# Writing the experts' up-projection biases into PSUM with ScalarE in place of matrix products

## The chip, the cores and the metric

The kernel runs on one core of a Trainium2 chip. The metric is the device time of one execution in microseconds, as the median of several runs. The engines are named as in the profile: PE is the matrix engine (PEld its weight loads), DVE the vector engine, ACT the scalar engine (ScalarE), POOL the general engine, SP the engine that only issues transfers. PSUM is the memory into which PE accumulates; it has 8 banks of 128 partitions x 512 floats of 32 bits.

## The reference

The program is three transformer blocks of different kinds, one after the other, on 512 tokens of width 1024. The change lies in the last of them, in its mixture of experts. A router picks 4 of 32 experts for each token; the tokens of an expert are put into blocks of 128, and each block is computed with its expert's weights:

```python
def clamped_swiglu(g, u):
    g = jnp.minimum(g, SWIGLU_LIMIT)
    u = jnp.clip(u, -SWIGLU_LIMIT, SWIGLU_LIMIT)
    return g * jax.nn.sigmoid(SWIGLU_ALPHA * g) * (u + 1)

# one block of tokens xs, of expert e: w1 is 1024 x 2048, b1 has 2048 values
hid = xs @ w1[e] + b1[e]
y = clamped_swiglu(hid[:, :1024], hid[:, 1024:]) @ w2[e] + b2[e]
```

The subject is the term b1[e]: one row of 2048 values that is added to each of the block's 128 token rows. b2 is added in a later stage.

## The kernel before, in words

The stage "experts" loops over up to 47 blocks of 128 tokens; 32 are filled with these inputs. The body of the loop holds two blocks, called the even and the odd one here; one run of the body is one pass. An engine that reaches the top of the body may need to load its function table again, which ACT does once for its copies (L3006) and once for Silu (L3017).

Each block has four up units. A unit is one PSUM bank of 128 tokens x 512 columns, 256 of the gate half and 256 of the linear half; units use banks 0 and 1 in turn (`unit_bank(u)` is bank u % 2). Then come two down banks (2 and 3) of 512 outputs each. The weights of a block are 12 halves of 1 MB (h = 0 to 7 up, 8 to 11 down), loaded by SP into a ring that holds a whole block (L2815): a half of the next block is loaded as soon as PE has consumed the same half of the block before.

Products are made exact to nearly 32 bits by splitting each operand into a leading and a rest part and adding three products (`three_passes`, L495 to L497). So each weight half passes through three engines: ACT casts it to its leading part (`mask`, L3006, into a ring of 4 buffers), DVE subtracts that to get the rest (`split_half`, a call of L489), and PE runs 4 x 3 matmuls of 128x512 on it. Semaphores tie them: `masked`, `split`, `consumed`.

After a unit DVE clips its linear half (`clip`, L3084), ACT takes Silu of its gate half (`open_unit`, L3017), DVE multiplies (`multiply_gate`, L3091), PE transposes the product (`turn_product`, L2943), ACT writes the leading part of the hidden values (`mask_hidden`, L3021) and DVE the rest (`split_hidden`, L3097). Each block also turns the gathered token rows of the next block (`turn_x` L2934, `keep_x` L3010, `split_x`), and at its end ACT copies the two down banks out (`store`, L3028) and issues their transfers (L3030).

The order of operations on each engine is written out by hand. On ACT it is: casts 3, 4, Silu 0, casts 5, 6, Silu 1, casts 7, 8, Silu 2, hidden 0 and 1, casts 9, 10, Silu 3, the turned rows, cast 11, hidden 2, cast 0 of the next block, hidden 3, cast 1, store 0, cast 2, store 1 (L3032 to L3055). On DVE: splits 2 and 3, clip 0, split 4, product 0, split 5, clip 1, split 6, product 1, split 7, clip 2, split 8, hidden 0 and 1, product 2, split 9, clip 3, split 10, product 3, hidden 2, splits 11 and 0, hidden 3, the turned rows, split 1 (L3100 to L3124).

The biases go the way of a product: the routing stage adds 1 to the linear half of b1, splits it into leading and rest rows (L2644, L2729) and stores both in HBM. SP loads 8 rows for each block (L2880, 16 KB). PE opens each up unit with one product (L2960) of these rows with a constant matrix `pick`, which has ones in the two rows of the unit and so adds leading and rest to every token; it has start=True and so clears the bank. PE waits for it until the clip and the Silu of the unit that had the bank before are done. `pick` and the zeroed `bias` tile are made at the start of the stage by POOL (L2911, L2913) and DVE (L3132).

Of the kernel before, what the change touches and what calls it, by code (L numbers as in the profile page):

```python
# [8 lines left out]
F32 = mybir.dt.float32  # L9
# [7 lines left out]
P = 128  # L17
# [474 lines left out]
def three_passes(pe, out, left, right, start, stop):  # L492

    (lh, ll), (rh, rl) = left, right
    pe.matmul(out, lh, rh, start=start, stop=False)  # L495
    pe.matmul(out, lh, rl, start=False, stop=False)  # L496
    return pe.matmul(out, ll, rh, start=False, stop=stop)  # L497
# [2073 lines left out]
def route(k, inputs, rows, bias_parts, residual, gate, dest, row_of, block_expert, gate_by_expert, x_rows, index, first_gathered,  # L2571
# [12 lines left out]
    with k.stage("route") as (sb, sem):  # L2584
        part_sums, by_token, zero = sb("part_sums", [P, T]), sb("by_token", [P, TT, D]), sb("zero", [1, D])
        b1_leading, b1_rest = sb("b1_leading", [P, BANK], F32R), sb("b1_rest", [P, BANK], F32R)
# [14 lines left out]
        turned, copied, cleared, b1_raised, b1_masked, b1_split = (sem(x) for x in (  # L2601
            "rows_turned", "rows_copied", "zero_cleared", "b1_linear_raised", "b1_masked", "b1_split"))
# [8 lines left out]
        with nc.Block() as block:  # L2611
            @block.sync
            def _(sp):
# [11 lines left out]
                sp.wait_ge(stored, 16 * 3)  # L2625
# [12 lines left out]
            def _(act):  # L2638
# [84 lines left out]
            def _(dve):  # L2723
# [4 lines left out]
                dve.wait_ge(b1_masked, 1)  # L2728
                rest_bits(dve, b1_rest[:, :], inputs.b1[:, :], b1_leading[:, :]).then_inc(b1_split, 1)  # L2729
# [88 lines left out]
def experts(k, rows, row_of, block_expert, bias_parts, results, x_rows, index, first_gathered, weights):  # L2818
# [7 lines left out]
    with k.stage("experts") as (sb, sem):  # L2826
# [4 lines left out]
        bias, pick = sb("bias", [P, 2, BANK], F32R), sb("pick", [P, UNITS, P], F32R)  # L2831
# [14 lines left out]
        passed, picked, cleared, zeroed = (sem(x) for x in ("waits_passed", "pick_ready", "zero_cleared", "empty_blocks_zeroed"))  # L2846
# [29 lines left out]
        with nc.Block() as block:  # L2876
            @block.sync
            def _(sp):
                def load_bias(s, expert):
                    sp.dma_start(bias[0:2 * UNITS, s, :].bitcast(F32),  # L2880
                                 bias_parts[bass.ds(expert, 1), :, :].rearrange("a r n -> r (a n)")).then_inc(bias_landed[s], 16)
# [47 lines left out]
            def _(pe):  # L2929
# [17 lines left out]
                def body(i, s, b):  # L2947
                    def passes(h, out, left, first, count):

                        high, low = (x.rearrange("p (k n) -> p k n", n=BANK) for x in (leading[h % LEADING], rest_half(h)))  # L2950
                        for kk in range(first, first + count):
                            n, up = kk % (KD // 2), h < 2 * UNITS
                            last = three_passes(pe, out, (left.leading[:, kk, :], left.rest[:, kk, :]), (high[:, n, :], low[:, n, :]),
                                                not up and kk == 0, kk == KD - 1)
# [403 lines left out]
```

## Time and profile before

| | |
|---|---|
| median of 3 runs | 3746.68 us (3740.35 to 3748.68) |
| the profiled execution | 3746.37 us, its span 3744.4 us |
| granted clock over the span | 0.927 of full speed |
| busy over the span | PE 3345.1 us, DVE 2304.6, ACT 1549.0, POOL 128.2 |
| DMA over the span | 651.20 MB, mean 174 GB/s |
| experts stage | from about 2481 us to about 3680 us of the span |

The profile records one execution. A busy time is the sum of an engine's instruction times; PE's records overlap each other, as its matmuls are pipelined. In a timeline a row has the start in us from the span's start, the duration in us, the engine, the line, the operation, what it writes and reads, the shapes and the count of merged instructions; in brackets stands how long the engine sat idle before it and what ended that.

### The profile page before, as it was taken

Reading aid. Unit: us, or ns where it says so; the run is one execution under the profiler, and the core shown is the slowest. Engines: PE = TensorE matmul, PEld = TensorE weight load, DVE = VectorE, ACT = ScalarE, POOL = GpSimd, SP = SyncE. Lnnn points to the kernel's source line nnn. Section 1 sums busy time; section 2 is a strip of 40 time slices with the busy share of each in tenths; the row PEclk is TensorE's granted clock in tenths of the full one; section 3 lists DMA queues with packets and bytes.
Section 4 is the critical chain, followed back from the end, with each engine's and each line's share of the span. In section 5 each row is a group of like instructions: output and inputs, shape, how many; then the busy total and the mean of one; then the engine's idle time right before and its main releaser. Section 6 shows DMA issues by size and latency. Waiting matters only on the chain. (4 is left out here: it accounts for less than half of the span.)

```text
span 3744.4 us, 46688 instructions
## 1 busy us (share of the span) xinstructions
PE 3345.1 (89%) x16502; PEld 2578.1 (69%) x16502; DVE 2304.6 (62%) x2928; ACT 1549.0 (41%) x1932; POOL 128.2 (3%) x112
## 2 busy tenths in 40 slices
PE   7887998999968878899987977869999999999996
PEld 5655886875437567788765754757777777777774
DVE  4375665347522365445454384468888888888886
ACT  1262332010033531110123143257777777777772
POOL 0000000000000000000000000010000000000001
PEclk8888999999979888699988988979999999999997
DMA  5401222231202000122355201069999999999997
GB/s 161 154 25 46 90 92 89 100 90 73 85 24 68 1 1 1 35 100 93 100 214 184 79 1 43 27 264 420 367 374 357 375 364 374 355 377 364 373 355 265
DMA packets 182932, 651.20 MB, mean 174 GB/s; under 512 B 14057, under 2 KB 95849, under 8 KB 125986
## 3 DMA queue, kind: packets, MB, share of 16 engines
q1 hardware_dynamic: 165922, 603.72, 43.8%
q0 software_dynamic: 7056, 25.69, 1.9%
q10 hardware_dynamic: 9840, 20.23, 1.4%
q8 instruction: 76, 1.25, 0.1%
q14 instruction: 38, 0.31, 0.0%
HBM read 615.99 MB, written 36.23 MB: 174 GB/s over the span
## 5 line engine op out<-in xcount | busy, mean ns | idle before, releaser
L489 DVE TENSOR_TENSOR experts_rest<-experts_weights,experts_leading 128x2048 fp32r<-128x2048 f32 x386 | 879.0, 2284 | 134.0 <-ACT experts_leading L3006 134.0
L3006 ACT CAST experts_leading<-experts_weights 128x2048 fp32r<-128x2048 f32 x387 | 725.3, 1904 | 52.7 <-ACT experts_y L3028 32.3
L495 PE MATMUL psum<-experts_leading,experts_xT_leading 128*128 128x512 f32 x1024 | 405.4, 396 | 8.0 <-DVE experts_rest L489 8.0
L496 PE MATMUL psum<-experts_rest,experts_xT_leading 128*128 128x512 f32 x1024 | 404.0, 394 | 0.0
L497 PE MATMUL psum<-experts_leading,experts_xT_rest 128*128 128x512 f32 x1024 | 402.5, 393 | 0.0
L495 PEld LDWEIGHTS psum<-experts_leading,experts_xT_leading 128*128 128x128 f32 x1024 | 192.4, 188 | 64.8 <-DVE experts_rest L489 22.0
L495 PE MATMUL psum<-experts_leading,experts_hidden_leading 128*128 128x512 f32 x512 | 211.8, 414 | 15.0 <-DVE experts_hidden_rest L3097 15.0
L497 PEld LDWEIGHTS psum<-experts_leading,experts_xT_rest 128*128 128x128 f32 x1024 | 192.6, 188 | 43.4
L496 PEld LDWEIGHTS psum<-experts_rest,experts_xT_leading 128*128 128x128 f32 x1024 | 192.7, 188 | 43.1
L496 PE MATMUL psum<-experts_rest,experts_hidden_leading 128*128 128x512 f32 x512 | 201.4, 393 | 0.0
L497 PE MATMUL psum<-experts_leading,experts_hidden_rest 128*128 128x512 f32 x512 | 201.0, 392 | 0.0
L495 PE MATMUL psum<-ff_up_source_leading,ff_up_leading 128*128 128x512 f32 x352 | 140.6, 399 | 10.0 <-DVE ff_up_source_rest L489 10.0
L497 PE MATMUL psum<-ff_up_source_leading,ff_up_rest 128*128 128x512 f32 x352 | 139.0, 395 | 0.0
L496 PE MATMUL psum<-ff_up_source_rest,ff_up_leading 128*128 128x512 f32 x352 | 138.5, 394 | 0.0
L495 PEld LDWEIGHTS psum<-experts_leading,experts_hidden_leading 128*128 128x128 f32 x512 | 96.1, 188 | 44.7 <-DVE experts_rest L489 28.0
L497 PEld LDWEIGHTS psum<-experts_leading,experts_hidden_rest 128*128 128x128 f32 x512 | 96.2, 188 | 22.2
L495 PE MATMUL psum<-erge_gate_source_leading,merge_leading 128*128 128x512 f32 x256 | 101.3, 396 | 9.7 <-DVE merge_gate_source_rest L489 7.5
L1519 ACT ACTIVATE merge_gate<-psum,parameters 128x512 f32<-128x512 f32 x32 | 22.1, 690 | 207.2 <-PE psum L497 207.1
L496 PEld LDWEIGHTS psum<-experts_rest,experts_hidden_leading 128*128 128x128 f32 x512 | 96.6, 189 | 16.2
L496 PE MATMUL psum<-merge_gate_source_rest,merge_leading 128*128 128x512 f32 x256 | 100.7, 393 | 0.0
L497 PE MATMUL psum<-erge_gate_source_leading,merge_rest 128*128 128x512 f32 x256 | 100.6, 393 | 0.0
L3017 ACT ACTIVATE experts_silu<-psum 128x256 f32<-128x256 f32 x128 | 49.2, 385 | 123.3 <-DVE experts_lin L3084 123.1
(753 smaller groups left out, 6813.1 us busy)
## 6 DMA issues: line engine op xcount, KB each, us to landing
experts_weights<-in_w_up SPq DMA_DIRECT2D x259, 1024.0 KB, 7.4
experts_weights<-in_w_down SPq DMA_DIRECT2D x128, 1024.0 KB, 7.6
ada_unit<-in_w_ada SPq DMA_DIRECT2D x12, 2048.0 KB, 18.1
expert_rows<-experts_y ACTq DMA_DIRECT2D x64, 256.0 KB, 7.8
merge_first<-in_w_merge SPq DMA_DIRECT2D x16, 768.0 KB, 4.4
merge_weights<-in_w_merge SPq DMA_DIRECT2D x16, 768.0 KB, 4.2
ff_up_first<-in_w_up SPq DMA_DIRECT2D x11, 1024.0 KB, 4.8
ff_up_weights<-in_w_up SPq DMA_DIRECT2D x11, 1024.0 KB, 4.7
```

Of the source, the lines that this page charges most:

```text
L489: return dve.tensor_tensor(out, src, leading.bitcast(F32), ALU.subtract)
L495: pe.matmul(out, lh, rh, start=start, stop=False)
L496: pe.matmul(out, lh, rl, start=False, stop=False)
L497: return pe.matmul(out, ll, rh, start=False, stop=stop)
L1519: act.activation(gate[:, s, :], k.bank(2 * s), ACT.Sigmoid, bias=col(bias, n + q * N)).then_inc(opened[s], 1)
L3006: act.copy(leading[h % LEADING], weights.half(h)).then_inc(masked, 1)
L3017: act.activation(silu[:, u % 2, :], unit_bank(u)[:, 0:HALF], ACT.Silu, scale=SWIGLU_ALPHA).then_inc(silued, 1)
```

## The change

The biases are no longer split. The routing stage stores one plain row of 512 values for each unit (`bias_rows`). In the experts stage SP loads the rows of two units at a time, broadcast to all 128 partitions (128 x 4 KB, twice a block): those of units 0 and 1 for the next block after the load of its half 0, those of units 2 and 3 behind the load of half 5. ACT copies a unit's rows into its PSUM bank (`set_bank`), right after the Silu of the unit that had the bank before, once that Silu and the clip are complete. PE waits for this copy and then only accumulates: no product has start=True in the up units. `pick`, its memset and its four DVE operations are gone, as are the memset of `bias` and the two splitting operations of the routing stage.

```diff
-    pe.matmul(out, lh, rh, start=start, stop=False)
+    pe.matmul(out, lh, rh, start=start, stop=False, skip_group_check=over)
...
+                sp.wait_ge(b1_stored, 16)
                 sp.wait_ge(known, 1)
...
                 act.wait_ge(b1_raised, 1)
-                act.activation(b1_leading[:, :], inputs.b1[:, :], ACT.Copy).then_inc(b1_masked, 1)
-                act.wait_ge(b1_split, 1)
-                for n, x in enumerate((b1_leading, b1_rest)):
-                    act.dma_start(bias_parts.rearrange("e (u c) n -> (e u) c n", c=2)[:, n, :], x[:, :].bitcast(F32)
-                                  ).then_inc(stored, 16)
+                act.dma_start(bias_rows.rearrange("e u n -> (e u) n"), inputs.b1[:, :]).then_inc(b1_stored, 16)
...
-                dve.wait_ge(b1_masked, 1)
-                rest_bits(dve, b1_rest[:, :], inputs.b1[:, :], b1_leading[:, :]).then_inc(b1_split, 1)
...
-        bias, pick = sb("bias", [P, 2, BANK], F32R), sb("pick", [P, UNITS, P], F32R)
+        bias = sb("bias", [P, UNITS, BANK])
...
-                def load_bias(s, expert):
-                    sp.dma_start(bias[0:2 * UNITS, s, :].bitcast(F32),
-                                 bias_parts[bass.ds(expert, 1), :, :].rearrange("a r n -> r (a n)")).then_inc(bias_landed[s], 16)
+                def load_bias(pair, expert):
+                    src = bias_rows[bass.ds(expert, 1), 2 * pair:2 * pair + 2, :].rearrange("a u n -> a (u n)")
+                    sp.dma_start(bias[:, 2 * pair:2 * pair + 2, :].rearrange("p u n -> p (u n)"),
+                                 src.broadcast_to([P, 2 * BANK])).then_inc(bias_landed[pair], 16)
...
                     for h in range(AHEAD, HALVES):
                         sp.wait_ge(consumed, b * HALVES + h + 1)
                         weights.load(k, sp, mine, h, landed[h])
+                        if h == 5:
+                            sp.wait_ge(preset, b * UNITS + 4)
+                            load_bias(1, mine)
                     for h in range(AHEAD):
                         sp.wait_ge(consumed, (b + 1) * HALVES + h + 1)
                         weights.load(k, sp, following, h, landed[h])
                         if h == 0:
-                            load_bias(1 - s, following)
+                            sp.wait_ge(preset, b * UNITS + 6)
+                            load_bias(0, following)
...
-                sp.wait_ge(cleared, 3)
                 load_bias(0, expert_at(0))
+                sp.wait_ge(cleared, 1)
...
-                pool.memset(bias[:, :, :].bitcast(F32), 0.0).then_inc(cleared, 1)
                 pool.memset(zero[:, :], 0.0).then_inc(cleared, 1)
-                pool.memset(pick[:, :, :].bitcast(F32), 0.0).then_inc(cleared, 1)
...
                     def up(u):
-                        pe.wait_ge(clipped, b * UNITS + u + 1)
-                        pe.wait_ge(silued, b * UNITS + u + 1)
-                        pe.matmul(unit_bank(u), pick[:, u, :], bias[:, s, :], start=True, stop=False)
+                        pe.wait_ge(preset, b * UNITS + u + 5)
...
-                    pe.wait_ge(bias_landed[s], i * 16 + 16)
...
+                def set_bank(u, b):
+
+                    act.wait_ge(silued, b * UNITS + u + 1)
+                    act.wait_ge(clipped, b * UNITS + u + 1)
+                    act.wait_ge(bias_landed[u // 2], b * 16 + 16)
+                    act.copy(unit_bank(u), bias[:, u, :]).then_inc(preset, 1)
...
                     open_unit(0)
+                    set_bank(2, b)
                     mask(5, b)
                     mask(6, b)
                     open_unit(1)
+                    set_bank(3, b)
                     mask(7, b)
                     mask(8, b)
                     open_unit(2)
+                    set_bank(0, b + 1)
                     mask_hidden(0)
                     mask_hidden(1)
                     mask(9, b)
                     mask(10, b)
                     open_unit(3)
+                    set_bank(1, b + 1)
                     keep_x(1 - s, i + s)
...
                     store(0)
-                    act.wait_ge(bias_landed[1 - s], (i + s) * 16 + 16)
                     mask(2, b + 1)
...
                 mask(0, 0)
+                set_bank(0, 0)
                 keep_x(0, 0)
+                set_bank(1, 0)
                 mask(1, 0)
...
-                dve.wait_ge(cleared, 3)
-                for u in range(UNITS):
-                    dve.tensor_tensor(pick[0:2 * UNITS, u, :], k.c("ident")[0:2 * UNITS, 2 * u:2 * u + 1].broadcast_to([2 * UNITS, P]),
-                                      k.c("ident")[0:2 * UNITS, 2 * u + 1:2 * u + 2].broadcast_to([2 * UNITS, P]),
-                                      ALU.add).then_inc(picked, 1)
```

## Rows read from the trace of the kernel before

**Rows 1.** The page, busy time of each engine over the span

```profile
PE 3345.1 (89%) x16502; PEld 2578.1 (69%) x16502; DVE 2304.6 (62%) x2928; ACT 1549.0 (41%) x1932; POOL 128.2 (3%) x112
```

**Rows 2.** By windows, one pass: us; busy PE, PEld, DVE, ACT, POOL; clock, DMA share, GB/s

```profile
2607.40:2681.60 74.20, 72.84 (x329) 58.32 (x328) 63.85 (x51) 55.86 (x49) 5.87 (x4) 1.00 0.97 370
```

**Rows 3.** Timeline of SP, the bias loads of two passes 15 apart

```profile
2533.09 0.34 SPq L2880 DMA_DIRECT2D experts_bias<-bias_parts  x1
...
3647.18 0.33 SPq L2880 DMA_DIRECT2D experts_bias<-bias_parts  x1
```

**Rows 4.** The view of the tile pick, its products: durations min/median/max in ns

```profile
L2960 PE MATMUL psum<-experts_bias,experts_pick x128: 387/397/763, 2488.1 to 3661.0; 128*128 128x512 f32 x128
```

**Rows 5.** Timeline of PE: matmuls in a row, then four later starts

```profile
2503.21 0.40 PE L2960 MATMUL psum<-experts_bias,experts_pick 128*128 128x512 f32 x1
2503.44 0.39 PE L495 MATMUL psum<-experts_leading,experts_xT_leading 128*128 128x512 f32 x1
...
2648.86 0.50 PE L495 MATMUL psum<-experts_leading,experts_xT_leading 128*128 128x512 f32 x1 [0.24 <-DVE experts_rest L489]
...
2655.09 0.50 PE L495 MATMUL psum<-experts_leading,experts_xT_leading 128*128 128x512 f32 x1 [0.16 <-DVE experts_rest L489]
...
2674.92 0.47 PE L495 MATMUL psum<-experts_leading,experts_hidden_leading 128*128 128x512 f32 x1 [0.96 <-DVE experts_hidden_rest L3097]
...
2711.07 0.47 PE L495 MATMUL psum<-experts_leading,experts_hidden_leading 128*128 128x512 f32 x1
```

**Rows 6.** Timeline of ACT, an even block and the odd one after it

```profile
2650.54 0.38 ACT L3017 ACTIVATE experts_silu<-psum 128x256 f32<-128x256 f32 x1
2650.82 3.70 ACT L3006 CAST experts_leading<-experts_weights 128x2048 fp32r<-128x2048 f32 x2
...
2655.76 3.70 ACT L3006 CAST experts_leading<-experts_weights 128x2048 fp32r<-128x2048 f32 x2
...
2669.18 0.40 ACT L3021 ACTIVATE experts_hidden_leading<-psum 128x256 fp32r<-128x256 f32 x1
...
2685.86 3.70 ACT L3006 CAST experts_leading<-experts_weights 128x2048 fp32r<-128x2048 f32 x2
...
2690.93 3.71 ACT L3006 CAST experts_leading<-experts_weights 128x2048 fp32r<-128x2048 f32 x2
...
2696.55 1.92 ACT L3006 CAST experts_leading<-experts_weights 128x2048 fp32r<-128x2048 f32 x1
...
2705.35 0.38 ACT L3021 ACTIVATE experts_hidden_leading<-psum 128x256 fp32r<-128x256 f32 x1 [0.17 <-PE psum L2943]
```

**Rows 7.** Timeline of DVE, the same two blocks

```profile
2652.74 2.29 DVE L489 TENSOR_TENSOR experts_rest<-experts_weights,experts_leading 128x2048 fp32r<-128x2048 f32 x1 [1.06 <-ACT experts_leading L3006]
...
2657.82 2.29 DVE L489 TENSOR_TENSOR experts_rest<-experts_weights,experts_leading 128x2048 fp32r<-128x2048 f32 x1
...
2687.92 2.29 DVE L489 TENSOR_TENSOR experts_rest<-experts_weights,experts_leading 128x2048 fp32r<-128x2048 f32 x1
...
2692.99 2.28 DVE L489 TENSOR_TENSOR experts_rest<-experts_weights,experts_leading 128x2048 fp32r<-128x2048 f32 x1
...
2698.82 2.28 DVE L489 TENSOR_TENSOR experts_rest<-experts_weights,experts_leading 128x2048 fp32r<-128x2048 f32 x1
...
2701.49 0.42 DVE L3084 TENSOR_SCALAR experts_lin<-psum 128x256 f32<-128x256 f32 x1 [0.39 <-PE psum L497]
```

**Rows 8.** Timeline of ACT: eight copies in routing, one copy and its transfer

```profile
2449.07 4.01 ACT L2651 COPY route_by_token<-psum 128x512 f32<-128x512 f32 x8 [1.65 <-PE psum L2676]
...
2676.57 0.59 ACT L3028 COPY experts_y<-psum 128x512 f32<-128x512 f32 x1 [1.80 <-PE psum L497]
2677.33 0.34 ACTq L3030 DMA_DIRECT2D expert_rows<-experts_y  x1
```

**Rows 9.** The view by windows, while gate rows are broadcast by transfers (L1656)

```profile
1192.00:1194.00 2.00, 0.00 (x0) 0.00 (x0) 0.00 (x0) 1.97 (x3) 0.00 (x0) 1.00 0.87 313
```

**Rows 10.** Timeline of ACT, start of the stage

```profile
2494.75 1.28 ACT L3006 ACT_TABLE_LOAD   x1 [6.92 <-DMA experts_weights<-in_w_up]
```

More of the change, by code:

```diff
@@ L489, in rest_bits, with three_passes @@
     return dve.tensor_tensor(out, src, leading.bitcast(F32), ALU.subtract)
-def three_passes(pe, out, left, right, start, stop):
+def three_passes(pe, out, left, right, start, stop, over=False):
     (lh, ll), (rh, rl) = left, right
-    pe.matmul(out, lh, rh, start=start, stop=False)
-    pe.matmul(out, lh, rl, start=False, stop=False)
-    return pe.matmul(out, ll, rh, start=False, stop=stop)
+    pe.matmul(out, lh, rh, start=start, stop=False, skip_group_check=over)
+    pe.matmul(out, lh, rl, start=False, stop=False, skip_group_check=over)
+    return pe.matmul(out, ll, rh, start=False, stop=stop, skip_group_check=over)
 class Parts:
@@ L2568, in retire, with route @@
             k.places.remove(place)
-def route(k, inputs, rows, bias_parts, residual, gate, dest, row_of, block_expert, gate_by_expert, x_rows, index, first_gathered,
+def route(k, inputs, rows, bias_rows, residual, gate, dest, row_of, block_expert, gate_by_expert, x_rows, index, first_gathered,
           weights):
@@ L2600, in route @@
             "logit_parts_ready", "logit_parts_copied", "logits_summed", "iota_summed", "iota_kept"))
-        turned, copied, cleared, b1_raised, b1_masked, b1_split = (sem(x) for x in (
-            "rows_turned", "rows_copied", "zero_cleared", "b1_linear_raised", "b1_masked", "b1_split"))
+        turned, copied, cleared, b1_raised, b1_stored = (sem(x) for x in (
+            "rows_turned", "rows_copied", "zero_cleared", "b1_linear_raised", "b1_stored"))
         rows_stored, stored = sem("rows_stored"), sem("others_stored")
@@ L2624, in _ @@
                 sp.wait_ge(rows_stored, 16 * (TT + 1))
-                sp.wait_ge(stored, 16 * 3)
+                sp.wait_ge(stored, 16)
             @block.gpsimd
@@ L2815, in load, with experts @@
         sp.dma_start(self.half(h), src.rearrange("a p n -> p (a n)")).then_inc(landed, 16)
-def experts(k, rows, row_of, block_expert, bias_parts, results, x_rows, index, first_gathered, weights):
+def experts(k, rows, row_of, block_expert, bias_rows, results, x_rows, index, first_gathered, weights):
     nc = k.nc
@@ L2845, in experts @@
         zero = sb("zero", [P, HALF])
-        passed, picked, cleared, zeroed = (sem(x) for x in ("waits_passed", "pick_ready", "zero_cleared", "empty_blocks_zeroed"))
+        passed, preset, cleared, zeroed = (sem(x) for x in ("waits_passed", "banks_preset", "zero_cleared", "empty_blocks_zeroed"))
         def unit_bank(u):
@@ L2953, in passes @@
                             last = three_passes(pe, out, (left.leading[:, kk, :], left.rest[:, kk, :]), (high[:, n, :], low[:, n, :]),
-                                                not up and kk == 0, kk == KD - 1)
+                                                not up and kk == 0, kk == KD - 1, up)
                         return last
                     def up(u):
-                        pe.wait_ge(clipped, b * UNITS + u + 1)
-                        pe.wait_ge(silued, b * UNITS + u + 1)
-                        pe.matmul(unit_bank(u), pick[:, u, :], bias[:, s, :], start=True, stop=False)
+                        pe.wait_ge(preset, b * UNITS + u + 5)
                         for part in range(2):
@@ L2997, in _ @@
                 turn_x(0, 0)
-                pe.wait_ge(picked, UNITS)
                 blocks(pe, body)
@@ L3060, in _ @@
                     act.sem_inc(y_stored[u], 16)
+                act.sem_inc(preset, 4)
                 act.wait_ge(consumed, HALVES)
                 mask(0, 0)
+                set_bank(0, 0)
                 keep_x(0, 0)
+                set_bank(1, 0)
                 mask(1, 0)
@@ L3177, in third_block @@
             weights = ExpertWeights(k)
-            route(k, inputs, rows, bias_parts, residual, gate, dest, row_of, block_expert, by_expert, x_rows, index, gathered, weights)
-            experts(k, rows, row_of, block_expert, bias_parts, results, x_rows, index, gathered, weights)
+            route(k, inputs, rows, bias_rows, residual, gate, dest, row_of, block_expert, by_expert, x_rows, index, gathered, weights)
+            experts(k, rows, row_of, block_expert, bias_rows, results, x_rows, index, gathered, weights)
             k.places.remove(weights.at)
```

3 lines of the change are left out of this document (1 added, 2 removed).

## The prediction

> **What bounds the kernel now.** I read the page first: its busy line [rows 1] puts TensorE (PE) at 89% of the span, so the first thought is that a product less on it is time saved. The stage that is changed is read in the view by windows. Two blocks of the expert loop, one pass of it, are 74.20 us in which PE is busy 72.84, DVE 63.84, ACT 55.86, at a granted clock of 1.00 and a DMA share of 0.97 [rows 2]. The queue that loads the biases gives the period exactly: one of its issues at 2533.09 and the same one 15 passes later at 3647.18, so 1114.09 / 15 = 74.27 us a pass [rows 3]. 128 picking products at 4 a block are 32 blocks, so 16 passes [rows 4].
>
> PE is nearly full, but not free. A matmul starts 0.23 us after the one before, the picking product too: 2503.21, then 2503.44 [rows 5]; the 397 ns of its record [rows 4] overlap the next. In the timeline of PE the start steps by more at four places of a pass: at 2648.86 and 2655.09 a unit's second half waits for DVE's split, at 2674.92 a down product waits 0.96 us for the split of the hidden values, and at 2711.07 the same place of the next block is reached with no wait shown [rows 5]. So in the even block (the first of a pass, which carries ScalarE's two table loads) PE does not set the pace: the loop ACT -> DVE -> PE does, and it starts again from the end of each block. In the odd block the two are nearly level.
>
> How tight that loop is stands in the timelines of ACT and DVE. ACT: silu of a unit, then two casts of weight halves. DVE: split, clip, split, product. In the even block the split at 2652.74 waited for the cast begun at 2650.82 [rows 6, 7], so a split can start 1.92 us after its cast. Set the other casts against their splits with that number: 2655.76 + 1.92 = 2657.68, split at 2657.82, 0.14 early; in the odd block 2685.86 against 2687.92, 0.14 early; 2690.93 against 2692.99, 0.14; 2696.55 against 2698.82, 0.35 [rows 6, 7]. So ACT has only 0.14 us a unit to spare, in spite of its 18 us of idle time a pass: it idles ahead of a silu, waiting for a clip, and the casts that DVE needs next stand behind that silu. The third unit of the even block is like the odd block's.
>
> **What goes.** Eight picking products a pass at 0.23 us: 1.84 us, 29.4 us over 16 passes, if PE set the end everywhere. In the even block that is worth nothing, for PE would only be earlier at splits it already waits for. In the odd block it is worth as much as the chain through DVE and ACT lets it be, which is below nothing once that chain is longer. Also gone: a bias DMA of 16 KB a block, the masking and splitting of the biases in the routing stage, two memsets and four small DVE operations at the start.
>
> **What comes on ACT.** Four copies of 128x512 from SBUF to PSUM a block, each right behind the silu of its unit, and each waiting first for that silu's own completion (it must not overwrite the bank that is being read). Before, the operation behind a silu began 0.28 us after the silu's start (2650.54, 2650.82), though the silu lasts 0.38 [rows 6]: the two overlapped. With the new wait they can't. The delay of what stands behind the copy is: rest of the silu 0.38, the time from an end to what waits for it, the time a copy takes in a row of copies, less the 0.28. For the second: ACT's copy of y begins at 2676.57, lasts 0.59 and its own DMA, which waits for it, is issued at 2677.33, so 0.17 [rows 8]; between 0 and 0.17, I take 0.15, near the row, as it is the same engine waiting for itself, and this time with three waits. For the third: eight copies 128x512 out of PSUM took 4.01 us, so (4.01 - 0.59) / 7 = 0.49 each [rows 8]. No row shows a copy into PSUM; I bound it by 0.28 (as a silu of half the size) and 0.59 (nothing overlapped) and take 0.49, the row of the same size. Delay d = 0.38 + 0.15 + 0.49 - 0.28 = 0.74 us.
>
> In sentences of their own: the Trainium skill, Advanced Engine Details and Errata, Network/Comms, says that a sequencer takes 50 to 100 ns to read a semaphore. With three reads of 100 ns d would be 0.89 and the total below 87 us in place of 68, so 3833 us; the one row with such a wait (0.17, with a DMA issue behind it) [rows 8] lies between one read and two and does not decide it.
>
> **The path with it.** Even block: the first copy stands ahead of the cast for which DVE already waits: +0.74. The second, behind the next silu, eats the 0.14: +0.60. The third eats the 0.35: +0.39. From there DVE is late at the last clip, ACT at the last silu, and the fourth copy stands ahead of the turned rows, the last cast and the hidden values (ACT at 2669.18 began with no wait, so all of it is passed on) [rows 6]: +0.74. That goes through DVE's splits to the down product that waited at 2674.92. Sum 2.47 us. Odd block: +0.60, +0.60, +0.39; DVE waited 0.39 there for PE ahead of the last clip (2701.49) [rows 7], which PE would now reach earlier, so -0.39; +0.74; and ACT waited 0.17 for PE ahead of the hidden values at 2705.35 [rows 6]: -0.17. Sum 1.77 us. One pass: 4.24 us = 8 d - 1.68. Times 16: 67.8 us. PE saves its 1.84 and then waits that much and 4.24 more.
>
> Also counted: the copy into the third unit's bank comes late for PE. In the even block it would end about 2650.54 + 0.38 + 0.15 + 0.59 = 2651.66, and PE wants the bank near 2651.75 less its savings; DVE's split for the half after is later anyway, so a few tenths of stall here are hidden. The other three are many microseconds early. DMA: two broadcasts of 128 partitions x 4 KB a block, 1.05 MB, on the queue of the weights. The nearest rows are the broadcasts of the gate rows, 313 GB/s at a share of 0.87, so 360 GB/s at full share [rows 9]: 2.9 us a block. The present load is 0.97 x 37.1 = 36.0 us by share; 38.9 together, under the new block of 37.13 + 2.12 = 39.25. Nothing is added, but the cover is only 0.3 us by this reading (by bytes it is more). The broadcasts wait on ACT's earlier copies; those were done long before the queue arrives there. Start of the stage: ACT waits 6.92 us for the fourth weight half [rows 10]. SP no longer waits for two of POOL's memsets, which brings that load up to 2 us forward, and 0.5 MB of biases stands ahead of it, 1.5 us back: I put 0, between -3 and +3.
>
> Sum: the profiled execution took 3746.37 us (span 3744.4 and 2.0 around it), the median of the three is 3746.68, no difference that counts. 3746.4 + 67.8 = 3814 us.
>
> **Rivals.** (A) Faster: the copies vanish in ACT's idle 18 us a pass and PE sets the pace. Then the 29.4 us come out: 3717 us. For it: PE busy 72.84 of 74.20, ACT only 55.86 [rows 2]. Against it: where that idle time lies, and the 0.14 us. It decides below d = 1.68 / 8 = 0.21 us, less than even the 0.28 of the smallest operation. (B) The DMA queues become the bound: the broadcasts, all from one row, run at half the rate of the row I used. 36.0 + 5.8 = 41.8 us a block, 4.7 more than 37.13, over 32 blocks 150 us: 3897 us. For it: the share of 0.97. Against it: no wait for a landing is in the stage after its start, and each weight load is issued as soon as its half is consumed, most of a block before its cast. With the copies free but the broadcasts at 360 GB/s it would give 38.9 a block, +57 us: 3803, on the same side as the forecast. (C) Gain and loss cancel, with d near 0.2 to 0.3: within 7 us of before. (D) The forecast's mechanism with the wait for its own silu costing nothing: d = 0.49, 2.24 a pass, 36 us: 3782 us. At the other end, 0.59 for the copy and 0.34 of handing over, d = 1.03, 6.56 a pass, 105 us: 3851.
>
> **Numbers.** Forecast with D, which is its lower end: 0.79; A 0.12; B 0.05; C 0.04. Range 3772 to 3846: from under D to near the upper end; outside lie A, B and C. A measurement of this kernel tells 0.2%, about 7.5 us, from no change. Slower 0.84, same 0.04, faster 0.12.
>
> **What would show it.** Right: the period of a pass grows from 74.27 to about 78.5; PE waits for DVE's splits and for the hidden split in both blocks, several us a pass; the cast behind each new copy starts about 1.0 us after the silu's start; the wait of DVE for ACT's casts is seen at nearly every unit. Wrong: a period near 72.4 with ACT's idle time ahead of each silu just shorter (A); ACT waiting for weights to land, pass after pass (B); a copy much shorter than 0.5 us, or no gap between silu and copy (D).

## The result, and the profile after

The changed kernel takes 3803.92 us (median of 5 runs, 3801.0 to 3805.38) against 3744.04 for the kernel before on the same chip (5 runs, 3740.35 to 3748.68). The ratio is 1.016, with a 95% interval of 1.0149 to 1.0171. It is 59.9 us slower. The forecast was 3814, in a range of 3772 to 3846.

The profiled spans are 3802.1 and 3744.4 us, 57.7 apart, and the rest of this section splits these 57.7. First the busy line of the page after, which answers to [rows 1]:

```profile
PE 3336.5 (88%) x16374; PEld 2553.3 (67%) x16374; DVE 2307.6 (61%) x2923; ACT 1625.7 (43%) x2061; POOL 141.4 (4%) x110
```

PE has 128 instructions fewer and ACT 129 more, with 77 us more of busy time on ACT. Next one pass by windows (us; busy PE, PEld, DVE, ACT, POOL; clock, DMA share, GB/s), which answers to [rows 2], and two windows of 2 us in the routing stage:

```profile
2656.82:2734.32 77.50, 72.16 (x322) 56.70 (x321) 64.17 (x51) 60.65 (x57) 7.37 (x4) 1.00 0.96 379
...
2453.00:2455.00 2.00, 2.00 (x13) 2.00 (x13) 0.00 (x0) 1.51 (x9) 0.00 (x0) 0.61 0.91 365
2455.00:2457.00 2.00, 2.00 (x11) 1.90 (x11) 0.00 (x0) 0.00 (x0) 0.00 (x0) 0.50 0.17 70
```

The pass is 77.50 us. PE is busy 0.68 less than before, ACT 4.79 more, the clock is full, and no engine is full. The timeline of SP gives the same place of each block. First two bias loads of the kernel before, which continue [rows 3]:

```profile
2569.26 0.33 SPq L2880 DMA_DIRECT2D experts_bias<-bias_parts  x1
...
2607.36 0.33 SPq L2880 DMA_DIRECT2D experts_bias<-bias_parts  x1
```

Then the loads of the first pair of units in the kernel after:

```profile
2496.46 0.42 SPq L2875 DMA_DIRECT2D experts_bias<-bias_rows  x1
...
2541.79 0.33 SPq L2875 DMA_DIRECT2D experts_bias<-bias_rows  x1
...
2656.82 0.33 SPq L2875 DMA_DIRECT2D experts_bias<-bias_rows  x1
...
2697.05 0.33 SPq L2875 DMA_DIRECT2D experts_bias<-bias_rows  x1
...
2734.32 0.33 SPq L2875 DMA_DIRECT2D experts_bias<-bias_rows  x1
...
3704.40 0.33 SPq L2875 DMA_DIRECT2D experts_bias<-bias_rows  x1
```

From 2541.79 to 3704.40 are 15 passes of 77.51 us, 3.24 more than the 74.27 of before [rows 3]: 48.5 of the 57.7 us. The odd block went from 36.17 (2533.09 to 2569.26) to 37.27, the even one from 38.10 (2569.26 to 2607.36) to 40.23: 1.10 and 2.13. The first of these loads moved from 2533.09 to 2541.79. So 8.7 us were lost before the first full pass, and 0.5 behind the fifteenth. (Two of the 32 blocks, the first and the last, lie outside the fifteen passes.)

Why a block is longer stands in the timeline of ACT (start, duration, idle time before and what ended it): the first silu of an even block, the third, and one unit of the odd block:

```profile
2663.83 0.39 ACT L3017 ACTIVATE experts_silu<-psum 128x256 f32<-128x256 f32 x1
2664.25 0.59 ACT L3011 COPY psum<-experts_bias 128x512 f32<-128x512 f32 x1
2664.77 3.70 ACT L2999 CAST experts_leading<-experts_weights 128x2048 fp32r<-128x2048 f32 x2
...
2674.98 0.39 ACT L3017 ACTIVATE experts_silu<-psum 128x256 f32<-128x256 f32 x1 [0.89 <-DVE experts_lin L3090]
2675.48 0.59 ACT L3011 COPY psum<-experts_bias 128x512 f32<-128x512 f32 x1
...
2706.56 0.39 ACT L3017 ACTIVATE experts_silu<-psum 128x256 f32<-128x256 f32 x1 [0.89 <-DVE experts_lin L3090]
2706.98 0.59 ACT L3011 COPY psum<-experts_bias 128x512 f32<-128x512 f32 x1
2707.51 3.71 ACT L2999 CAST experts_leading<-experts_weights 128x2048 fp32r<-128x2048 f32 x2
2712.10 0.38 ACT L3017 ACTIVATE experts_silu<-psum 128x256 f32<-128x256 f32 x1 [0.89 <-DVE experts_lin L3090]
```

and the timeline of DVE beside the last four rows:

```profile
2709.44 2.29 DVE L489 TENSOR_TENSOR experts_rest<-experts_weights,experts_leading 128x2048 fp32r<-128x2048 f32 x1 [0.38 <-ACT experts_leading L2999]
2711.65 0.42 DVE L3090 TENSOR_SCALAR experts_lin<-psum 128x256 f32<-128x256 f32 x1
```

The cast follows its silu by 0.94 us (2663.83 to 2664.77), where it was 0.28 [rows 6]: a delay of 0.66. And the unit in the odd block can be added up as one closed loop of ACT and DVE: silu to copy 0.42 (2706.56 to 2706.98), copy to cast 0.53, cast to the split that waits for it 1.93 (2707.51 to 2709.44), split to clip 2.21, clip to the next silu 0.45. Sum 5.54, which is the distance of the two silus (2706.56, 2712.10). PE is not in it. What PE and DVE lose by it stands in the view of waits over that pass (for what; us in total, times, longest):

```profile
PE psum L495 <- DVE experts_hidden_rest L3103: 3.0, 3, 1.0
PE psum L495 <- DVE experts_rest L489: 2.3, 4, 1.0
...
DVE experts_rest L489 <- ACT experts_leading L2999: 11.8, 11, 2.6
DVE experts_hidden_rest L3103 <- ACT experts_hidden_leading L3021: 3.1, 2, 1.6
```

DVE waits 11 times a pass for a cast, at nearly every unit. PE stands 5.3 us for DVE; two of these waits, 1.0 and 0.3 us, are in the odd block.

The 8.7 us ahead of the full passes come from three places. The first cast of the stage begins at 2483.71, in the kernel before at 2481.43: 2.28 are lost in routing. From there to the first silu it is 3.95 us less than before (2502.00 less 2481.43 is 20.57; 2500.33 less 2483.71 is 16.62), as the 6.92 us wait for the fourth half [rows 10] is gone. Then the timeline of ACT in the first block shows:

```profile
2501.25 0.59 ACT L3011 COPY psum<-experts_bias 128x512 f32<-128x512 f32 x1 [0.53 <-DMA experts_bias<-bias_rows]
...
2511.98 0.38 ACT L3017 ACTIVATE experts_silu<-psum 128x256 f32<-128x256 f32 x1 [0.89 <-DVE experts_lin L3090]
2520.22 0.59 ACT L3011 COPY psum<-experts_bias 128x512 f32<-128x512 f32 x1 [7.86 <-DMA experts_bias<-bias_rows]
```

The copy for the next block's first unit, behind the third silu, waits 7.86 us for biases that SP issued at 2496.46, 23.7 us before. From the first silu to the fourth it is 25.54 us (2500.33 to 2525.87) where it was 15.68: 9.86 more, of which these waits are 8.4. With 2.28 - 3.95 + 9.86 + 0.5 for the rest of the block the 8.7 are there.

### The profile page after: what moved, and what is told of

It reads as the page before. It is cut to its first block and busy times, and to the rows that moved or that the text cites. A ratio compares the mean times of both kernels' runs of the same rounds, so it can differ in the third digit from the quotient of the medians.

```text
span 3802.1 us, 46733 instructions
## 1 busy us (share of the span) xinstructions
PE 3336.5 (88%) x16374; PEld 2553.3 (67%) x16374; DVE 2307.6 (61%) x2923; ACT 1625.7 (43%) x2061; POOL 141.4 (4%) x110
```

## The experiments

All are compared with the kernel before on the same chip. "Pass" is the distance of two function table loads at the top of the loop, in the profiled execution.

| run | ratio to before, 95% | pass, us |
|---|---|---|
| after | 1.016 [1.0149, 1.0171] | 77.51 |
| e_before_copies | 1.0144 [1.0128, 1.0159] | 77.58 |
| e_before_loads | 0.9995 [0.9986, 1.0004] | 74.27 |
| e_loads_once | 1.0141 [1.0126, 1.0157] | 77.32 |
| e_no_bias | 0.9962 [0.9947, 0.9977] | 73.26 |
| e_fourth_late | 1.0109 [1.0093, 1.0124] | 76.15 |
| e_all_late | 0.9982 [0.9973, 0.9991] | 73.35 |
| e_route_kept | 1.0157 [1.0142, 1.0173] | 77.47 |
| e_route_whole | 1.0154 [1.0138, 1.017] | 77.40 |
| e_all_three | 0.9963 [0.995, 0.9977] | 73.34 |
| e_late_early_whole | 0.9965 [0.9951, 0.9978] | 73.29 |

### The copies alone, on the kernel before

```diff
+                def idle_copy(u, b):
+                    act.wait_ge(silued, b * UNITS + u + 3)
+                    act.wait_ge(clipped, b * UNITS + u + 3)
+                    act.copy(idle_to[:, :], idle_from[:, :])
...
                     open_unit(0)
+                    idle_copy(0, b)
                     mask(5, b)
```

and the same behind the other three. The picking products stay; the copies go from SBUF to SBUF and their result is not used.

> The kernel before, products and all, with one idle copy of 128x512 from SBUF to SBUF on ACT behind each silu, waiting for it as the copies of the changed kernel do. Theory: it costs what the change costs in the loop, since PE has slack under the longer chain and its eight products are hidden then: a pass of 77.5 to 77.9, the whole 3744 + 16 x 3.4 = 3798 (3792 to 3804), without the losses of routing and of the first block. Rival, ACT's 18 us of idle time a pass take the copies: 3744 to 3750. Rival, the products' removal did pay its 1.84 us a pass in the changed kernel: then 3744 + 16 x (3.24 + 1.84) = 3825.

Measured: 3792.78 against 3740.18 us. By windows, and in the timeline of ACT:

```profile
2642.07:2719.65 77.58, 73.57 (x330) 58.34 (x329) 64.16 (x51) 60.68 (x57) 6.35 (x4) 1.00 0.93 352
```

```profile
2649.32 0.38 ACT L3025 ACTIVATE experts_silu<-psum 128x256 f32<-128x256 f32 x1
2649.73 0.62 ACT L3019 COPY experts_idle_to<-experts_idle_from 128x512 f32<-128x512 f32 x1
2650.26 3.70 ACT L3008 CAST experts_leading<-experts_weights 128x2048 fp32r<-128x2048 f32 x2
```

Again 0.94 from silu to cast, and a pass of 77.58 us. The four copies a block at this place give the whole growth of the pass by themselves, with no broadcast and with the eight products still there. So in the changed kernel the missing products are worth about 0.3 us a pass (77.58 less the 77.32 of the kernel without broadcasts, below), as far as these idle copies, which write to SBUF, cost what those into PSUM do: the cast follows its silu by the same 0.94.

### The broadcasts alone, on the kernel before

```diff
                         weights.load(k, sp, mine, h, landed[h])
+                        if h == 5:
+                            sp.wait_ge(wide_landed, b * 32 + 16)
+                            load_wide(1, mine)
...
                             load_bias(1 - s, following)
+                            sp.wait_ge(wide_landed, b * 32 + 32)
+                            load_wide(0, following)
```

`load_wide` is the changed kernel's broadcast of two bias rows, from the input, into a tile that nothing reads.

> The kernel before, with the changed kernel's broadcasts added (twice 128 x 4 KB a block, into a tile that nobody reads, each waiting for the landing of the one before), nothing else. Theory: no pass is longer, 74.2 to 74.4 us; the whole within 5 us of the kernel before, perhaps some us longer in the first block, where SP waits for a late landing. Rival, the DMA queues are full at a share of 0.97: 0.97 x 37.1 + 2.9 = 38.9 us a block, a pass of 77.8, +57 us.

Measured: 3741.01 against 3742.17 us. By windows, the pass of [rows 2] with the broadcasts in it:

```profile
2607.40:2681.60 74.20, 72.87 (x330) 58.31 (x329) 63.90 (x50) 55.87 (x49) 5.86 (x4) 1.00 1.02 420
```

In this pass the DMA share is 1.02 where it was 0.97, and the bytes went from 370 to 420 GB/s. But that is not the level of the loop: in the first three passes the queue still works off what was issued at the start of the stage. A later pass of the same run:

```profile
3236.61:3310.88 74.27, 72.94 (x330) 58.38 (x329) 63.90 (x51) 55.95 (x49) 5.86 (x4) 1.00 0.99 396
```

From the fourth full pass on the share is 0.99 to 1.00 at 395 to 399 GB/s (the last pass, with less to load, has 379), where the kernel before has 0.96 to 0.98 at 366 to 369. The median time from issue to landing of an up weight half falls from 19.4 us in the first full pass over 11.8 in the window 2700 to 2774 to between 7.9 and 9.5 later. The pass is 74.27 us at either level (74.66 the first), and from 2560 us on no engine waits for a weight half. Rival B is refuted: the broadcasts do not make the DMA queues the bound of this loop.

### The broadcasts away from the changed kernel

```diff
-                        if h == 5:
-                            sp.wait_ge(preset, b * UNITS + 4)
-                            load_bias(1, mine)
...
-                        if h == 0:
-                            sp.wait_ge(preset, b * UNITS + 6)
-                            load_bias(0, following)
...
                 load_bias(0, expert_at(0))
+                load_bias(1, expert_at(0))
```

with the copies waiting for a constant 16.

> The changed kernel with its bias rows broadcast once, at the start of the stage; all 32 blocks then get the first expert's biases, the other 64 transfers are left out. The copies stay. Theory, ACT's order: a pass stays at 77.5 us; only the 7.86 us wait for a landing in the first block goes, so 3796 to 3800. Rival, the 1.05 MB a block are what costs: a pass falls back to 74.3 or below, the whole to 3744 to 3755.

Measured: 3793.62 against 3740.18 us, and a pass of 77.32, 0.19 below that of the changed kernel. At most that much of the 3.24 is the broadcasts'. The time lies 2.4 us below the expected range, which was reckoned from a kernel before of 3744, 3.9 more than it took on this chip.

### Neither products nor copies

```diff
                     def up(u):
-                        pe.wait_ge(preset, b * UNITS + u + 5)
+                        pe.wait_ge(clipped, b * UNITS + u + 1)
+                        pe.wait_ge(silued, b * UNITS + u + 1)
```

with every `set_bank` and `load_bias` out, and the first product of a unit starting the sum.

> Leaves the up-projection's biases out altogether: no picking product, no copy, no broadcast; the first product of a unit clears the bank, behind the same waits on clip and silu as in the kernel before. It prices the products alone. Theory: in the even block the loop through ACT and DVE sets the pace, so only the odd block gains, 0.6 to 0.9 us; a pass of 73.3 to 73.7 and the whole near 3735 (3730 to 3740), with routing's 2.3 us still lost as in the changed kernel. Rival, PE sets the pace in both blocks: 72.4 a pass, 3744 - 29 + 2 = 3717.

Measured: 3724.99 against 3740.18 us. The pass by windows:

```profile
2635.40:2708.66 73.26, 71.27 (x322) 56.90 (x321) 63.72 (x51) 55.70 (x49) 6.67 (x4) 1.00 0.97 371
```

This kernel leaves the biases out, so its pass serves as a floor for the ways to bring them in. It lies 1.01 us a pass below the kernel before, not 1.84. By the distance of ACT's first copy of y from block to block, the even block went from 38.08 to 37.98 and the odd one from 36.16 to 35.28: the products of the even block are worth 0.1, almost nothing, as the prediction said, and those of the odd block 0.9 of their 0.92. The pass is at the low edge of what was expected, the time 5 us below its range.

### One copy a block at another place

```diff
                     open_unit(3)
-                    set_bank(1, b + 1)
                     keep_x(1 - s, i + s)
...
                     mask(0, b + 1)
+                    set_bank(1, b + 1)
```

> The changed kernel with only the fourth of the block's copies moved (the one for unit 1 of the next block: from behind silu 3 to behind cast 0 of the next block, just ahead of ACT's wait for the last transposes). Theory: that copy's whole delay of 0.66 us is passed on in both blocks, so a pass falls by 1.2 to 1.4 us from 77.51 to about 76.2, the whole from 3798 (beside 3740 for the kernel before on this chip) to about 3777. Rival, the four copies act together only through ACT's total busy time: the same busy time, so the same 77.5.

Measured: 3779.95 against 3742.17 us. The pass by windows:

```profile
2646.85:2723.00 76.15, 71.84 (x322) 56.76 (x321) 64.15 (x51) 60.36 (x56) 7.37 (x4) 1.00 0.98 386
```

Two copies a pass moved, 1.36 us won, 0.68 for each, which is the delay of 0.66 read from the rows. ACT's busy time stays what it was (60.36 of 76.15, before the move 60.65): it is the place of the copy that costs, not ACT's total.

### All four copies at another place

```diff
                     open_unit(0)
-                    set_bank(2, b)
                     mask(5, b)
+                    set_bank(2, b)
                     mask(6, b)
```

and in the same way `set_bank(3, b)` behind `mask(7, b)`, `set_bank(0, b + 1)` behind `mask(9, b)`, and the fourth as above, two casts later. So each stands behind the one cast for which DVE waits.

> The changed kernel with each of ACT's four copies moved behind the next cast or two, into ACT's idle time (units 2 and 3: behind cast 5 and cast 7; unit 0 of the next block: behind cast 9; unit 1: behind cast 0 of the next block). Theory, ACT's order: the copies cost nothing there, they no longer wait for a silu that is just running; a pass falls from 77.51 us to 73.3 to 73.8, a little under the 74.27 of the kernel before, since the eight products stay gone; with the 8.7 us that routing and the first block lost in the changed kernel the whole comes to 3741 us (3736 to 3748), some 60 us under the changed kernel. Rival, the broadcasts on the DMA queues cost the time: they are the same here, so a pass stays near 77.5 and the whole at 3795 to 3805. Rival, PE sets the pace once the copies are hidden: a pass of 74.27 - 1.84 = 72.4, the whole near 3724.

Measured: 3733.4 against 3740.18 us. By windows, then the timeline of ACT in an even block, then one row of PE's in the same block:

```profile
2639.80:2713.15 73.35, 71.10 (x322) 56.88 (x321) 63.71 (x51) 59.84 (x57) 6.63 (x4) 1.00 1.02 420
```

```profile
2647.05 0.38 ACT L3017 ACTIVATE experts_silu<-psum 128x256 f32<-128x256 f32 x1
2647.33 1.90 ACT L2999 CAST experts_leading<-experts_weights 128x2048 fp32r<-128x2048 f32 x1
2649.12 0.59 ACT L3011 COPY psum<-experts_bias 128x512 f32<-128x512 f32 x1
2649.64 1.91 ACT L2999 CAST experts_leading<-experts_weights 128x2048 fp32r<-128x2048 f32 x1
2652.00 0.39 ACT L3017 ACTIVATE experts_silu<-psum 128x256 f32<-128x256 f32 x1 [0.45 <-DVE experts_lin L3090]
```

```profile
2649.84 0.49 PE L495 MATMUL psum<-experts_leading,experts_xT_leading 128*128 128x512 f32 x1 [1.42 <-ACT psum L3011]
```

The cast again follows the silu by 0.28, and the copy fits into time in which ACT had waited for the next clip: from silu to silu 4.95 us, where the changed kernel takes 5.54 in its odd block. The pass is 4.16 us shorter than with the same copies at their first places, and 0.09 above the floor, though ACT is busy 59.84 of it. The price is a wait of PE for the copy, 1.42 us in the even block. There it is nearly free: the even block is 38.08 us long by the copies of y, 0.1 above the floor, and the odd one 35.27. In total the gain is only 6.8 us over the kernel before, where 16 passes of 0.92 are 14.7: the start takes the rest: the wait for biases in the first block is still 6.29 us (at 2512.72 of its timeline of ACT), and the clock in routing is lost as in the changed kernel. The time is 2.6 us below the expected range, the pass within its own.

### Routing as before

The first of these puts the splitting of the biases back into routing, with one transfer; its result isn't used.

```diff
                 act.wait_ge(b1_raised, 1)
+                act.activation(b1_leading[:, :], inputs.b1[:, :], ACT.Copy).then_inc(b1_masked, 1)
+                act.wait_ge(b1_split, 1)
                 act.dma_start(bias_rows.rearrange("e u n -> (e u) n"), inputs.b1[:, :]).then_inc(b1_stored, 16)
```

> The changed kernel with the two splitting operations of b1 put back into the routing stage (their result isn't used), in the old order ahead of ACT's transfer. Theory: ACT then copies the token rows as late as in the kernel before, PE's transposes end later, its idle time ahead of the counts is back at 1.2 us from 1.8 and its clock stays at 1.00 there: the group of count products takes 2.4 us and not 3.9, the experts stage begins 2.3 us earlier than in the changed kernel, the whole about 3796. Rival, the slow products come from something else in this execution: then they take 3.9 us here too.

Measured: 3800.19 against 3742.17 us, 4 us above what was expected: the clock was not kept, as the rows below show. The second adds the second transfer too:

```diff
+                act.dma_start(unread.rearrange("e u n -> (e u) n"), b1_rest[:, :].bitcast(F32)).then_inc(b1_stored, 16)
```

> The changed kernel with all of the old routing work of b1 back: both splitting operations and both transfers, the second into a tensor that nobody reads. With the splitting alone put back PE still idled 1.66 us ahead of its count products and they took 3.67 us, since ACT issued one transfer and not two and so began the token rows' copies 0.5 us earlier than in the kernel before. Theory: with the second transfer back the idle time is 1.2 us, the 20 count products take 2.4 us at a granted clock of 1.00, and the experts stage starts 2.3 us earlier relative to the start of routing than in the changed kernel. Rival, the clock there hangs on something other than that idle time: then they take 3.5 us or more again.

Measured: 3798.59 against 3741.48 us. What is to be compared are the 20 products that count the chosen experts, in the timeline of PE. The kernel before:

```profile
2453.01 2.42 PE L2693 MATMUL psum<-route_chosen,constants 128*128 128x32 f32 x20 [1.17 <-DVE route_chosen L2742]
```

The changed kernel:

```profile
2452.86 3.97 PE L2689 MATMUL psum<-route_chosen,constants 128*128 128x32 f32 x20 [1.82 <-DVE route_chosen L2736]
```

e_route_kept:

```profile
2446.27 3.67 PE L2692 MATMUL psum<-route_chosen,constants 128*128 128x32 f32 x20 [1.66 <-DVE route_chosen L2741]
```

e_route_whole, and beside it its window over these products:

```profile
2451.55 2.42 PE L2694 MATMUL psum<-route_chosen,constants 128*128 128x32 f32 x20 [1.14 <-DVE route_chosen L2743]
```

```profile
2451.60:2453.90 2.30, 2.30 (x21) 2.26 (x21) 0.00 (x0) 2.27 (x9) 0.00 (x0) 1.00 0.99 392
```

The same 20 products take 2.42 us at a granted clock of 1.00 and 3.97 where it fell to 0.61 and 0.50 (windows of the changed kernel above); the group behind them takes 1.06 and 1.92. That is the 2.3 us of routing (1.55 and 0.86, less 0.15 by which the changed kernel reaches them earlier). In these four kernels the clock fell where PE had idled 1.66 or 1.82 us ahead of the products and was kept with 1.14 and 1.17. So with the whole of the old routing work it was kept. Then the next kernel, with the same routing code, lost it again:

```profile
2444.77 3.64 PE L2694 MATMUL psum<-route_chosen,constants 128*128 128x32 f32 x20 [1.22 <-DVE route_chosen L2743]
```

So that the old work in routing keeps the clock is not shown. Over the twelve kernels of this study the clock was kept in four, the kernel before, its two variants and e_route_whole, with 1.13 to 1.17 us of idle time ahead of the products, and fell in the eight others, with 1.22 to 1.83. That goes together, but no run changes the idle time alone. Shown is that the 2.3 us are the clock; what decides on it stays open. The totals of these kernels and of the changed one can't be told apart (their intervals overlap).

### The versions with an earlier bias load

```diff
                             load_bias(1, mine)
+                        if h == 8:
+                            sp.wait_ge(preset, b * UNITS + 6)
+                            load_bias(0, following)
...
-                        if h == 0:
-                            sp.wait_ge(preset, b * UNITS + 6)
-                            load_bias(0, following)
```

e_all_three has this, the late copies and the routing of e_route_kept:

> All copies late as before, the splitting operations of routing put back, and the load of the biases of units 0 and 1 issued behind the load of half 8 in place of half 0 of the next block, so that it stands ahead of four weight halves in the first block's queue. Theory: a pass of 73.35 us as with the copies late; the 6.3 us wait for a landing in the first block is gone or under 1 us; the clock in routing is kept, 2.3 us. Together about 8 us under the version with late copies alone: 3725 (3720 to 3731) beside 3740. Rival, the first block is bound by its weights' landings in any case: then only the 2.3 us come, 3731.

Measured: 3726.94 against 3742.17 us, in the expected range, but without the 2.3 us of routing that were counted in it: the 20 products take 3.67 us there. e_late_early_whole has the routing of e_route_whole in its place:

> Late copies, early load of the next block's first biases and the whole old routing work of b1. Theory: as the version with all three, less 2.3 us of routing: 3725 (3718 to 3730) beside 3742 for the kernel before. Rival, the second transfer costs what it gives: 3727 as before.

Measured: 3727.4 against 3741.48 us, the time of the rival. One pass of it, and what ACT waited for biases in its first block (view of waits):

```profile
2633.32:2706.61 73.29, 71.13 (x322) 56.90 (x321) 63.72 (x51) 59.79 (x56) 6.64 (x4) 1.00 1.02 420
```

```profile
ACT psum L3018 <- DMA experts_bias<-bias_rows: 2.0, 1, 2.0
```

The long wait is gone; 2.0 us are left, at the first copy of the stage. Both kernels beat the kernel before by 14 to 15 us (about 0.4%, clear of the noise) and the changed one by 74 to 75, reckoned from each one's distance to the kernel before. They are the fastest here that bring the biases in, and the edit does pay when its copies stand one or two casts later and its load for units 0 and 1 four halves earlier. The routing code makes no difference between them.

## Why the prediction was right, and which of its terms were not

**The mechanism was as forecast.** The copies stand ahead of the cast for which DVE waits, the loop ACT and DVE grows, and PE's saved products become waits: e_before_copies and e_all_late show it from both sides. Period 77.51 for about 78.5, cast 0.94 behind the silu for about 1.0, DVE's waits at nearly every unit, PE's waits in both blocks: as listed. Rival A (the copies vanish) and C fell by the pass, B by e_before_loads. Rival D (the wait for its own silu costs nothing) fell by the rows of ACT: the overlap is lost, 0.42 from silu to copy where 0.28 was from silu to cast.

**The delay d was 0.66, not 0.74.** The silu's 0.38 and the copy's step of 0.52 or 0.53 (forecast 0.49) came near. The hand-over was put at 0.15, by the row of a DMA issue that waits for its copy [rows 8]. It measured 0.03: the copy at 2664.25 stands 0.42 behind a silu of 0.39. At the third unit it was 0.11 (2674.98 to 2675.48). That row held the start of a transfer, which seems to be another thing than an engine that waits for itself. The Trainium skill, Advanced Engine Details and Errata, Network/Comms, has 50 to 100 ns for reading a semaphore's value; three such reads would be 0.15 to 0.30 by an estimate from that page, and the trace does not agree with the sum: all three waits together cost 0.03 to 0.11.

**The even block follows the formula, the odd one does not quite.** With d = 0.66 the prediction's even block is 4 x 0.66 - 0.14 - 0.35 = 2.15; measured 2.13. Its odd block is 4 x 0.66 - 1.19 = 1.45; measured 1.10. Two gains were left out there. The kernel before was late for the turned rows, which its timeline of ACT shows by the gap alone:

```profile
2701.95 0.38 ACT L3017 ACTIVATE experts_silu<-psum 128x256 f32<-128x256 f32 x1 [1.32 <-DVE experts_lin L3084]
2702.37 1.03 ACT L3010 ACTIVATE experts_xT_leading<-psum 128x1024 fp32r<-128x1024 f32 x1
```

From start to start it is 0.42, where two such operations otherwise take 0.28, as in [rows 6]. The copy between them hides that 0.14 (that it was a wait for PE is read from the order of the code, not from a row). And the removed wait on the biases' landing, ahead of a cast, gave back about 0.09 between the issue of a store and that cast. The last 0.12 us a pass are not explained. So a pass was forecast at 4.24 more, and measured at 3.24: 0.64 of the difference is d (8 x 0.08), 0.35 the odd block. The forecast was 67.8 us and the spans give 57.7. (By the medians it is 59.9.) The difference of 10.1 to the spans is made up so: 15 passes forecast 1.0 too long (15.1), a sixteenth forecast at 4.24 of which only 0.5 is found behind the fifteenth (3.7), less the 8.7 us lost ahead of the passes.

**The start was put at 0, and 6.4 us came there.** Up to the first silu the term was right in kind and larger than forecast: 3.95 us won, where 3 was the end of the range. But "the other three are many microseconds early" is false in the first block. It was argued from the steady state, where a copy finds its biases landed. In the first block SP issues all that the ring can hold nearly at once (nine weight halves and one broadcast from 2486.73 to 2492.64), and a broadcast behind that backlog landed 23.7 us after its issue. The removed wait for a weight half was replaced by a longer one for a bias row. About 2 of the 6.4 us (9.86 less the 8.4 of waits, and the 0.5) are the copies' ordinary delay in this block, which the forecast had in its sixteen passes; 4.4 are the start's own.

**Routing was costed at nothing and cost 2.3 us.** Taking work off ACT and DVE there brought in no time and PE's clock fell. These two misses, with the copies' ordinary delay in the first block, make the 8.7 us, and that cancels about half of the 18.8 us (15.1 and 3.7) by which the passes were overestimated. So the total looks better than its terms, and that part is luck.

**The DMA term was right, for a thin reason.** "Nothing is added" holds, but the cover of 0.3 us by share was no real measure of it. The shares added up to 38.9 us a block; in e_before_loads the block is 37.1 us with the broadcasts in it, the share rose only to 0.99 or 1.00, and nothing waits.

## What to carry to other kernels

An operation moved to an engine with 18 us of idle time can cost its whole length if it stands ahead of the one result that the next engine waits for, and next to nothing behind it (here four copies a block, 77.51 and 73.35 us a pass); so look for the place by the waits of the engine downstream, and only then at the busy shares. Check a transfer's cover in the first turn of a loop as well as in the steady one, for there it queues behind everything that fills the buffers. And what a removed operation is worth on the busiest engine is bounded by the floor of a kernel that has neither the old nor the new way (here 1.0 us a pass and not 1.84): it is cheap to run and tells at once how much can be won.

## What the runs showed of the hardware

A wait of ACT for its own operation before costs first of all the overlap: 0.28 from start to start becomes 0.42, with 0.03 of it past the end of the record. The copies themselves, in the view by tile (durations in ns, min/median/max):

```profile
L3011 ACT COPY psum<-experts_bias x130: 588/591/593, 2487.4 to 3726.0; 128x512 f32<-128x512 f32 x130
...
L3028 ACT COPY experts_y<-psum x64: 575/582/590, 2536.9 to 3739.6; 128x512 f32<-128x512 f32 x64
```

A copy of 128x512 from SBUF into PSUM takes 0.591 us, one out of PSUM 0.582, and one from SBUF to SBUF 0.62 (e_before_copies). The Trainium skill, ScalarE: Activation LUTs, Step-by-step: what each stage is for, calls PSUM the lower-latency destination for an activation: for these copies out of SBUF the traces agree, by 0.03 us.

In e_before_loads the DMA engines moved 420 GB/s at a share of 1.02 for three passes, while the backlog of the start was worked off, and then 395 to 399 GB/s at 0.99 to 1.00, with no engine waiting for a weight half in either. The median time from issue to landing of an up half over the passes was 8.5 us, where it was 7.4 in the kernel before.

The granted clock fell from 1.00 to 0.50, from the upper to the lower of its two levels, while PE ran 20 short products in routing, in eight of the twelve kernels, and stayed at 1.00 in the other four. The same products took 3.57 to 3.97 us in place of 2.42. PE's pause ahead of them was 1.22 to 1.83 us in the eight and 1.13 to 1.17 in the four; that the pause is the cause is not shown.
